# One layer step with expert retrieval: the samples' projections, attention and pooling move from the first group of blocks to the third

### Which function is being tuned?

```python
def layer_step(x, pool_prev, pos0, attn_fn, ...):
    z = x @ w_in                                   # pool channels | q | k | v | two gates
    pool_out, pool_state = pool_mixer(p, pool_prev, pos0, w_pool_mix, pool_scale)
    attn_out, k_state, v_state = attn_fn(q, k, v)  # window 128; samples: with cache_k, cache_v
    m = g_pool * (pool_out @ w_up_pool) + g_attn * (attn_out @ w_up_attn)
    x = layer_norm(ALPHA * x + m @ w_out, ln1_g, ln1_b)
    x = layer_norm(ALPHA * x + peer(x, ...), ln2_g, ln2_b)
    return x, k_state, v_state, pool_state

def peer(x, ...):          # 8 heads, top 16 of 128*128 experts for every row
    u = jnp.take(expert_u, idx, axis=0)
    h = gelu(einsum('td,thkd->thk', xb, u))
    return einsum('thk,thkd->td', gate * h, jnp.take(expert_v, idx, axis=0))
```

### What does the change do?

The samples' 32 columns leave the input of the first group and join that of the third. Their keys, values, pool inputs and queries are projected there, their attention runs as one more turn ahead of the group's own, and their pooling follows the group's pooling. The caches, the pooling state and the mask are loaded by `load_samples` ahead of the third group's weights, into ring tiles 0 and 1, which leave the ring some 7 batches ahead of the group's first unit and come back about 40 batches later. The states are stored from there, between two weight loads, and GpSimd waits for these stores when the tiles come back instead of ahead of the first gather. The scores' bias is kept in a small tile of its own.

```diff
-X0 = META + SAMP
-COLS = X0 + GN
+COLS = META + GN
...
 def x0(g):
-    return X0 if g in (0, WITH) else 0
+    return META if g == 0 else SAMP if g == WITH else 0
...
-        period = (self.place["mix"] - at - 0.5) / passes(self.g)
-        return at + 0.3 + (i + f) * period
+        first = 1 if self.g == WITH else 0
+        period = (self.place["mix"] - at - 0.5) / (passes(self.g) + first)
+        return at + 0.3 + (i + first + f) * period
...
+AWAY = {tile: BATCH * int(CLOCKS[WITH].unit(POS_K) - 7) + tile for tile in (0, 1)}
+LEAVE.update(AWAY)
+BACK = {tile: BATCH * int(CLOCKS[WITH].attention(0, 0.0) + 9) + tile for tile in (0, 1)}
-JOIN = {ROWS34: RING,
+JOIN = {ROWS34: RING, **BACK,
...
+            def load_samples():
+                for tile in BACK:
+                    last = LAST_OF[tile]
+                    if on_dve(last):
+                        sp.wait_ge(vslot_free, dve_slots(last))
+                    else:
+                        sp.wait_ge(slot_free, pe_slots(last))
+                for c in range(4):
+                    sp.dma_start(sPool[:, c, :, 0:PSTATE], stT[:, c]).then_inc(early_in, 16)
+                sp.dma_start(sMask, smask_c).then_inc(early_in, 16)
+                sp.dma_start(sSink, sink_rows).then_inc(early_in, 16)
+                for s in range(SEQS):
+                    sp.dma_start(kX[:, s, 0:WIN], ckT[:, s, :]).then_inc(early_in, 16)
+                sp.dma_start(vX, cv_rows).then_inc(early_in, 16)
+
             def load_group(g):
+                if g == WITH:
+                    load_samples()
...
-                    if g == 0 and pos == POS_QRY + 1:
+                    if g == WITH and pos == POS_GATE + 2:
                         store_states()
...
-            pool.wait_ge(early_out, 16 * EARLY_STORES)
...
-                    if s == 1:
-                        hold(pool, s_o, 1)
+                    if s == min(BACK_AT.values()):
+                        hold(pool, early_out, 16 * EARLY_STORES)
+                        hold(pool, s_o, 1)
+                        hold(pool, pool_ready, WITH + 1)
...
             def sample_attention():
-                count = passes(0)
-                yield CLOCKS[0].attention(count, 0.02)
+                clock = CLOCKS[WITH]
+                yield clock.attention(-1, 0.16)
...
-                if g == 0:
-                    yield CLOCKS[0].attention(2, 0.47) + 1.0
+                if g == WITH:
+                    yield at + 0.8 * 4
+                    dve.wait_ge(early_in, 15 * 16)
```

More of the change, by code:

```diff
@@ L118, in first_col @@
 def first_col(g):
-    return SAMP if g <= WITH else 0
+    return SAMP if g == WITH else 0
 INNER = max(first_col(g) + SIZES[g] * P for g in range(GROUPS))
 def x0(g):
-    return X0 if g in (0, WITH) else 0
+    return META if g == 0 else SAMP if g == WITH else 0
 def cols(g):
@@ L183, in __init__ @@
         blocks = SIZES[g] + (g == WITH)
-        turns = passes(g) + (g == 0)
+        turns = passes(g) + (g == WITH)
         cost = {}
         for pos in range(POS_GATE):
-            cost[pos] = n + (0 if g else X0 if pos < POS_Q else SAMP)
+            cost[pos] = wide if g else n + (META if pos < POS_Q else 0)
         for pos in range(POS_GATE, POS_UP):
@@ L353, in plan_sums @@
         for pos in range(POS_OUT):
-            put(pe, t.unit(pos), 8 * 0.0015 * (n if pos < POS_GATE else wide), 1.5)
+            put(pe, t.unit(pos), 8 * 0.0015 * wide, 1.5)
         for k in range(N_OUT):
@@ L362, in plan_sums @@
             put(dve, t.attention(i, 0.47), 1.8, 1.0)
+        if g == WITH:
+            put(pe, t.attention(-1, 0.02), 10.0, t.attention(-1, 0.96) - t.attention(-1, 0.02))
+            put(dve, t.unit(POS_Q) + 4.8, 5.0)
+            put(dve, t.attention(-1, 0.23), 5.0)
         for c in range(4):
@@ L481 @@
 TILE, USE, BEFORE = plan_ring()
+BACK_AT = {tile: TILE.index(tile, at) for tile, at in BACK.items()}
+LAST_OF = {tile: max(s for s in range(BACK[tile]) if TILE[s] == tile) for tile in BACK}
 def interleave(*parts):
@@ L518, in layer_kernel @@
         pscale = sb("pscale", [P, 4])
+        sB = sb("sB", [P, WIN + DSEQ])
         ln2g = sb("ln2g", [P, D])
@@ L571, in layer_kernel @@
         kX = early(0, 0, SEQS, WIN + DSEQ)
[L572 to L583, removed]
+        sPool = early(0, 1056, 4, SEQS, PSTATE + DSEQ)
+        sQ = early(0, 1664, 4, 32)
+        sV = early(0, 1792, P)
+        sSmall = early(0, 1920, 16)
+        sSink = early(0, 1940, 2)
+        vX = early(1, 0, SEQS, P)
+        sMask = early(1, 1024, 2, 288)
+        sT1, sT2 = [att[:, a:a + SEQS * (PSTATE + DSEQ)].rearrange("p (s i) -> p s i", s=SEQS) for a in (1024, 1280)]
+        sS = att[:, 0:576].rearrange("p (t n) -> p t n", t=2)
+        sPT = att[:, 1024:1792].rearrange("p (t n) -> p t n", t=2)
         flip = early(4, 0, P)
@@ L670, in c0_of @@
         def c0_of(g):
-            return META if g == WITH else x0(g)
+            return 0 if g == WITH else x0(g)
         def l0_of(g):
-            return 0 if g == WITH else first_col(g)
+            return 0
         def x_of(g):
@@ L778, in store_states @@
                 sp.wait_ge(early_in, 15 * 16)
-                sp.wait_ge(proj_evac, POS_Q)
+                sp.wait_ge(proj_evac, WITH * PROJ + POS_Q)
                 sp.dma_start(k_sample, kX[:, :, DSEQ:DSEQ + WIN]).then_inc(early_out, 16)
@@ L801, in _ @@
                 load_unit(0, pos)
[L802 to L808, removed]
             for g in range(GROUPS):
@@ L830, in _ @@
                             hold(pool, idx_ready, part_count(n, k))
-                    if s == 1:
-                        hold(pool, s_o, 1)
                     if s == SPARE:
                         hold(pool, unit_done, POS_QRY)
-                    if BEFORE[s] is not None:
+                    if s == min(BACK_AT.values()):
+                        hold(pool, early_out, 16 * EARLY_STORES)
+                        hold(pool, s_o, 1)
+                        hold(pool, pool_ready, WITH + 1)
+                    if s in BACK_AT.values():
+                        pass
+                    elif BEFORE[s] is not None:
                         if on_dve(BEFORE[s]):
@@ L936, in projections @@
                             act.wait_ge(built, 1)
+                        if g == WITH:
+                            act.wait_ge(early_in, 15 * 16)
                     if pos >= POS_GATE and g and scores_before(g, pos - POS_GATE):
@@ L944, in projections @@
                             nc.scalar.activation(kT[:, 0:META], ps[:, 0:META], copy)
+                        if g == WITH:
                             nc.scalar.activation(kX[:, :, WIN:WIN + DSEQ],
-                                                 ps[:, META:X0].rearrange("p (s i) -> p s i", s=SEQS), copy)
+                                                 ps[:, 0:SAMP].rearrange("p (s i) -> p s i", s=SEQS), copy)
                         m = nc.scalar.activation(kT[:, P:P + w], ps[:, x0(g):cz], copy)
@@ L956, in projections @@
                             nc.scalar.activation(poolT[:, c, 0:META], ps[:, 0:META], copy)
+                        if g == WITH:
                             nc.scalar.activation(sPool[:, c, :, PSTATE:],
-                                                 ps[:, META:X0].rearrange("p (s i) -> p s i", s=SEQS), copy)
+                                                 ps[:, 0:SAMP].rearrange("p (s i) -> p s i", s=SEQS), copy)
                         m = nc.scalar.activation(poolT[:, c, HIST:HIST + w], ps[:, x0(g):cz], copy)
                     elif pos < POS_GATE:
-                        m = nc.scalar.activation(qT[:, pos - POS_Q, lo(g, first_col(g)):first_col(g) + w],
-                                                 ps[:, META if g == 0 else x0(g):cz], copy)
+                        m = nc.scalar.activation(qT[:, pos - POS_Q, 0:first_col(g) + w], ps[:, c0_of(g):cz], copy)
                     else:
@@ L981, in attention @@
                     act.wait_ge(o_ready, k)
+                if g == WITH and i == 0:
+                    act.wait_ge(s_o, 1)
                 nc.scalar.activation(PT, wide[1][:, :], copy).then_inc(pt_evac, 1)
@@ L990, in sample_attention @@
             def sample_attention():
-                n = passes(0)
-                yield CLOCKS[0].attention(n, 0.37)
+                t = CLOCKS[WITH]
+                yield t.attention(-1, 0.3) + 0.01
                 act.wait_ge(s_max, 1)
@@ L997, in sample_attention @@
                 nc.scalar.activation(sSmall[:, 6:8], sSmall[:, 6:8], ACT.Exp).then_inc(s_exp, 1)
-                yield CLOCKS[0].attention(n, 0.71)
+                yield t.attention(-1, 0.71)
+                act.wait_ge(o_ready, pass0(WITH))
                 for k in range(2):
@@ L1003, in sample_attention @@
                                          copy).then_inc(s_pt_evac, 1)
-                yield CLOCKS[0].query(4) - 0.5
+                yield t.attention(-1, 0.96)
                 act.wait_ge(s_o, 1)
@@ L1008, in sample_attention @@
```

(66 more changed lines are left out.)

9 lines of the change are left out of this document (2 added, 7 removed).

### What did one profiled run look like?

How to read it: one execution, slowest core, us unless ns; L and a number is a source line. 1 busy time by engine, 2 the same in 40 slices (tenths; PEclk the granted TensorE clock), 3 DMA queues, 4 the chain that set the end, 5 groups by cost and what they waited for, 6 DMA issues and landing times.

```text
span 3105.9 us, 31170 instructions
## 1 busy us (share of the span) xinstructions
PE 2643.5 (85%) x8204; PEld 1435.9 (46%) x8204; DVE 2297.3 (74%) x4977; ACT 955.6 (31%) x3100; POOL 1233.7 (40%) x1060
## 2 busy tenths in 40 slices
PE   8889999899998888999999879899877777676665
PEld 7866676555544444544444436434322222222222
DVE  2479668888866676888997676788878877666666
ACT  2124323333432232322444221433322322222222
POOL 0123433343443444334444444433454444544542
PEclk9989999999999999999999999999999998988988
DMA  9999999999999999999999999999999999999996
GB/s 284 250 414 417 384 417 419 419 419 419 420 420 418 420 408 412 411 402 414 404 408 380 418 420 420 421 420 418 419 421 421 421 421 422 421 421 422 421 421 259
DMA packets 203654, 1255.14 MB, mean 404 GB/s; under 512 B 31100, under 2 KB 34764, under 8 KB 67920
## 3 DMA queue, kind: packets, MB, share of 16 engines
q0 software_dynamic: 152064, 1107.36, 86.3%
q1 hardware_dynamic: 48656, 139.92, 12.5%
q10 hardware_dynamic: 2760, 5.88, 0.5%
HBM read 1247.39 MB, written 5.79 MB: 403 GB/s over the span
## 4 chain that ended last, share of the span: by engine, by line
DMA 44%; PE 32%; DVE 16%; issue 4%; ACT 2%; DVEq 1%; POOL 1%; ACTq 0%; POOLq 0%
DMA ring<-in_uv,idx 38%; PE acc L1103 15%; PE wide L1084 9%; DVE ring L1382 7%; DMA wring<-in_uv,idx 3%; PE wide L1301 3%; DVE acc_v L1393 2%; DMA wring<-in_w_q 2%; PE wide L1272 2%; DVEq L1366 1%; PE wide L1200 1%; DMA bias<-in_uv,idx 1%; POOL ring L848 1%; PE wide L1182 1%; ACT diag L893 1%
## 5 line engine op out<-in xcount | busy, mean ns | idle before, releaser
L848 POOL DMA_INDIRECT ring<-in_uv,idx x906 | 1054.3, 1164 | 1560.8 <-PE acc L1103 1044.8
L1103 PE MATMUL acc<-ring,diag 128*128 128x512 f32 (+1 forms) x2808 | 1373.1, 630 | 271.7 <-ACT diag L893 258.0
L1382 DVE CUSTOM_DVE_ANT_0 ring<-ring,xb 128x1024 f32<-128x1024 f32 x906 | 1097.0, 1225 | 469.5 <-DMA ring<-in_uv,idx 433.7
L1103 PEld LDWEIGHTS acc<-ring,diag 128*128 128x128 f32 (+1 forms) x2808 | 540.6, 199 | 975.2 <-issue 956.8
L879 ACT ACTIVATE hgelu<-hdot 128x2 f32<-128x2 f32 x528 | 107.2, 203 | 1723.3 <-DVE hdot L1382 1722.8
L1084 PE MATMUL wide<-xm,wring 128*128 128x256 f32 (+5 forms) x2352 | 608.6, 408 | 19.5 <-DMA wring<-in_w_q 18.4
L1084 PEld LDWEIGHTS wide<-xm,wring 128*128 128x128 f32 x2352 | 429.0, 197 | 214.0 <-issue 107.8
L893 ACT ACTIVATE diag<-ident,hw 128x128 f32<-128x128 f32 x813 | 294.3, 396 | 47.9 <-PE acc L1103 5.0
L1393 DVE SCALAR_TENSOR_TENSOR acc_v<-ring,hw,acc_v 128x1024 f32<-128x1024 f32 x204 | 262.1, 1285 | 38.2 <-ACT hw L882 17.9
L882 ACT ACTIVATE hw<-hgelu,gate 128x1 f32<-128x1 f32 x1056 | 253.6, 287 | 37.0 <-issue 0.7
L1301 PE MATMUL wide<-wring,big 128*128 128x256 f32 (+1 forms) x536 | 124.8, 379 | 0.0
(11 more groups left out here) (242 smaller groups left out, 1992.7 us busy)
## 6 DMA issues: line engine op xcount, KB each, us to landing
wring<-in_w_a SPq DMA_DIRECT2D x141, 512.0 KB, 7.9
wring<-in_w_q SPq DMA_DIRECT2D x64, 576.0 KB, 8.1
ring<-in_uv,idx POOLq DMA_INDIRECT x906, 20.7
ring<-in_w_a SPq DMA_DIRECT2D x27, 512.0 KB, 8.2
out_y_prompt<-xb ACTq DMA_DIRECT2D x7, 512.0 KB, 7.9
att<-in_ln_g SPq DMA_DIRECT2D x4, 512.0 KB, 12.1
att<-in_ln_b SPq DMA_DIRECT2D x4, 512.0 KB, 15.2
xm<-in_xT SPq DMA_DIRECT2D x1, 1536.0 KB, 10.5
```

The lines of the kernel that those rows point to most:

```text
L848: pool.indirect_dma_start(slot(s), None, uv, bass.IndirectOffsetOnAxis(ap=idx[:, n % LISTS, j:j + 1], axis=0))\
L1103: k = mm(acc[0:width, c * 512:(c + 1) * 512], diag[:, r % DIAGS, 0:width], slot(s)[:, D + c * 512:D + (c + 1) * 512], start=(s == first), ...
L1382: V.tensor_tensor_reduce(u, u, x, 1.0, 0.0, ALU.mult, ALU.add, hdot[:, k, j:j + 1])\
```

### How fast was the old version?

| | |
|---|---|
| time, median of 3 runs | 3105.37 us (3103.68 to 3107.17) |
| the profiled execution | 3107.77 us, span 3105.9 us |
| PE busy | 2643.5 us (85%) |
| DVE busy | 2297.3 us (74%) |
| ACT busy | 955.6 us (31%) |
| DMA moved | 1255.14 MB, mean 404 GB/s |
| packets under 512 B | 31100 of 203654 |
| chain of work that ended last | DMA 44%, PE 32%, DVE 16% |

### What happened to the run time?

Change in run time: +0.74%.

The kernel takes 3129.46 us after the change (median of 5 runs, 3123.71 to 3134.41) and 3104.09 us before it (5 runs). The ratio is 1.0074, with a 95% interval of 1.0063 to 1.0085: about 23 us slower. The profiled execution took 3131.48 us, its span is 3129.7 us.

A forecast was written before the change was run, and what follows sets the result against it. From about 140 us the DMA engines bound the kernel, ahead of the first gather TensorE; minus 10.5 us in front plus 18.5 us added gave about 8 us slower, 3113 us, range 3098 to 3131 us.

The forecast's parts named there:

- the added cost: Behind the first gather, where queues are full: samples' loads, stores and pooling state in 60-byte pieces, about 18 to 19 us.
- The gain in the front: Ahead of the first gather: less TensorE work on the samples' columns, so the first gather starts 10 to 11 us earlier.
- The samples' scores: In TensorE's front: 2.4 us saved in the main form, estimated as much again with narrow scores and transposes.
- the load in small pieces: In the queue ahead of the third group's weights: loading the pooling state in 60-byte pieces, estimated at 5 us.
- the store in small pieces: Where the queues are full: storing the pooling state in 60-byte pieces, estimated at 8 us from its front DMA share.
- the rest of the transfers: Where the queues are full: loads and stores of about 2.3 MB, costing 5.5 us at 420 GB/s.
- the estimate of the pieces: Pooling state in 60-byte pieces: 8 us for the store, 5 us for the load, from the store's DMA share of 2.12.
- Two ring tiles less: In the ring while gathers still queue: two tiles fewer should cost nothing by themselves.
- The way to a faster kernel: Small pieces slip between gathers' packets, costing only bytes: 10.5 minus 5.5 us gained, 3100 us; chance of faster 0.25.

### Why the direction was right and the size too small

The change was forecast 8 us slower, with 3131 us as the upper bound and a chance of 0.49 for slower, and is 23 us slower, at 3129 us. That the range still holds the median is luck: the added cost was nearly twice the one forecast, and two of the five runs (3131.48 and 3134.41 us) lie above the bound.

**Main cause.** The pooling state of the samples, moved in 4096 pieces of 60 bytes each way, stands in SyncE's queue ahead of the third group's input and weights, at a time when gathers keep the DMA engines busy. Its store kept SyncE for 41 us, so that a weight tile was issued late, and TensorE waited 20.6 us for it. Its load kept SyncE for 14 us only, and the input behind it was issued no later than before the change (618.6 us, where it was 624.4); but the input took 25.7 us to land where it had taken 9.4, and TensorE, which had come to it earlier, waited 20.5 us. TensorE works in order, with the experts' matmuls behind these waits; no ring tile came free, and the gathers stopped until the DMA engines moved 2 GB/s (645 to 650 us). With the state in 256 pieces of 960 bytes each way, and the transfers at the same places in the queue, both long waits are gone and the time is that of the kernel before (ratio 1.0004, 0.9994 to 1.0013). This is shown.

**The gain in the front, put at 10 to 11 us by an earlier first gather: right in sum, not in its parts.** The change without the samples' transfers is 11.8 us faster than the kernel before (7 to 16 us). But with the change the first gather itself is only 6.8 us earlier. The samples' scores were counted as 2.4 us and as much again for the narrow ones and the transposes, from summed busy times; in the chain of the kernel before, wide and narrow scores together stand for 2.35 us (53.41 to 55.76 us), though their busy times add up to 4.2 us: they overlap. And with the front shorter, TensorE waits 1.3 us for the position bias on its way through memory. What makes up for it is a term that the forecast left out: the samples' product of the attention with the cached values, 6.4 us of busy time, which stood in TensorE's order from 125.57 to 130.85 us. It lay behind what the first gather waits for and ahead of the next 24 matmuls of the retrieval queries (which choose the experts), which now start 12.3 us earlier (118.71 us, where it was 130.98); just ahead of the third group TensorE is still 11.3 us ahead. TensorE's waits for query weights from 136 to 260 us fell too, from 17.3 to 9.7 us, so that how much of the 11.8 us each gives is not shown. That the sum came out right is luck: a term that was too large and terms that were left out cancel.

**The added cost, put at 18 to 19 us: this is the term that was mis-sized.** It came to 11.8 + 23 = 35 us. By parts: the load in small pieces 9 us (some 5 to 14) where 5 were estimated, the store in small pieces 12 us (some 8 to 17) where 8 were estimated, and the rest of the transfers 13 us where 5.5 us were counted for their bytes. Only together are the pieces clear of their estimate: 22 us (17 to 26) where 13 were forecast. The 13 us are the difference of two ratios to the kernel before, 0.9962 with no transfers and 1.0004 with the state in whole rows, whose intervals allow 6 to 20 us, so that whether they hold more than bytes stays open.

**Where the estimate of the pieces failed.** It was taken from the front, where the store slowed nobody (moving the state in whole rows there changed nothing: ratio 0.9995, 0.9986 to 1.0004): the time that the engines need for the pieces. In a busy stretch that is the smaller part. With the same pieces issued one or two between weight loads instead of in two lumps, the kernel is 7 us (3 to 11) slower than with whole rows, not 22. The other 15 us (10 to 19) go with the lumps, and in the trace what the lumps bring is the chain from held queue to idle engines. The forecast named that chain ("The weights of the third group stand behind both in the same queue") but used it only to say that little would hide, not as a cost of its own: a stall of 20 us outlasted what the ring had in flight, and behind it the tiles had to be freed and filled again.

The Trainium skill, "DMA: Bandwidth & Descriptors", section "Queues, rings and completion order", says that each DMA engine takes turns between the queues that have work and takes the descriptors of one queue in order. By that rule a lump holds what stands behind it on its own queue while another queue's gathers go on. The trace agrees: from 620 to 640 us the engines still move 415 GB/s, while the input issued at 618.6 us needs 25.7 us to land, where it had needed 9.4 us.

**Two ring tiles less should cost nothing: right.** With the two tiles alone taken away for the same 40 batches the ratio to the kernel before is 1.0006 (0.9997 to 1.0016).

**The way to a faster kernel, small pieces slipping in between the gathers' packets at the cost of their bytes: wrong.** Even spread out, they left the kernel 0.27% slower than before (0.17% to 0.36%). In whole rows (1.0004) the shorter front and the transfers just cancel.

**Too late, or too much in one queue?** With the samples' loads in one lump 18 batches earlier the kernel took 1.0120 times the time of the kernel before, with a wait of 26.1 us on a query weight: the stall went where the lump went.

### What carries over to other kernels?

Before moving small transfers out of a front in which the queues have room, see which queue they will stand in and what stands behind them: here, where other transfers filled the engines, a lump of 60-byte pieces held SyncE for 41 us as a store and 14 us as a load, where it had taken 2.3 and 9.2 us in the front. Gather such rows on the chip and move them whole; here four short copies by ScalarE were worth 22 us. And a saving at the front of a transfer-bound kernel is only kept if the transfers that leave the front cost less behind it. When such a saving is summed up, list every piece of work that moves, also that which stands behind the first gather's path.

### What did the runs show of the hardware that was not expected?

Issuing one 60 KB store in 60-byte pieces took SyncE 0.4 to 0.6 us in the front of the kernel before and up to 18.7 us in the lump beside the gathers. Its load, among weight loads, took up to 4.0 us an issue there. Gathers alone do not make an issue so long: with the same stores spread between weight loads, beside the same gathers, the longest took 2.4 us, and of the loads 4.8 us, where the lump's longest took 8.2 us. What fills up in the queue is not seen in the traces.

A stall of TensorE was paid for twice here, though the second price is small. The granted clock was 0.50 from 640 to 645 us and from 790 to 800 us, after TensorE had idled; it is the lower of its two levels, 1.2 of 2.4 GHz. In the order of instructions of TensorE after the change, the first unit behind the wait takes 2.1 us longer than the next one of the same shape (start, us, what):

```profile
644.28 4.18 PE L1112 MATMUL wide<-xm,wring 128*128 128x288 f32 x8 [20.54 <-DMA xm<-in_xT]
...
651.73 2.10 PE L1112 MATMUL wide<-xm,wring 128*128 128x288 f32 x8
```
